# An S5 scan unit in two pieces between gate merges, and the second state input half a down projection later, in a fused gMLP and S5 block on eight cores

### What does this kernel compute?

```python
xn = rmsnorm(h, norm_gain)
u_a, v_a, z_a, x_b, z_b, g_a, g_b = split(xn @ w_in)
# branch A
y_a = gelu(u_a) * (tril(W_s) layernorm(gelu(v_a)) + b_s)      # chunks of 128 positions
y_a = (y_a * silu(z_a)) @ w_a_down
# branch B: diagonal complex state space, h_t = Abar h_{t-1} + Bbar u_t
y_b = Re(C h) + D * x_b
p, q = split(gelu(y_b) @ w_glu)
y_b = (p * sigmoid(q) * silu(z_b)) @ w_b_down
# merge
h = h + (sigmoid(g_a) * y_a + sigmoid(g_b) * y_b) @ w_out
out = rmsnorm(h, final_gain)
```

### Which lines change?

The unit of the second half is cut in two functions, `unit_sums` (the first four instructions with their waits) and `unit_scan` (the scans with theirs). In the first half they stand behind one another as before. In the second half VectorE's order after ad1 becomes: sums 4; merges of ad2; scans 4, sums 5; merges of ad3; scans 5; merges of ad4; sums 6; merges of ad5; scans 6, sums 7; merges of ad6; scans 7; merges of ad7. On TensorE `states(3)` stands behind m = 22, the first of ad4's two tiles, instead of ahead of it.

```diff
-                if m == 21:
+                if m == 22:
                     pe.wait_ge(dve_scan, 8 * st + 6)
                     states(3)
...
-            def unit(u):
+            def unit_sums(u):
                 G = u % 4
                 n = 8 * st + u
                 a, b = unit_in(u), unit_buf(u)
...
                 dve.tensor_tensor(out=a[:, :, 1, :], in0=a[:, :, 1, :], in1=b[:, :, 0, :], op=ALU.subtract).then_inc(dve_gi, 1)
+
+            def unit_scan(u):
+                G = u % 4
+                n = 8 * st + u
+                a, b = unit_in(u), unit_buf(u)
                 dve.wait_ge(dve_gi, 2 * (n + 1))
...
             for u in range(4):
-                unit(u)
+                unit_sums(u)
+                unit_scan(u)
...
-                    if h == 1 and 1 <= ct < 5:
-                        unit(3 + ct)
+                    if h == 1:
+                        if ct in (2, 3, 5, 6):
+                            unit_scan((4, 5, 6, 7)[(2, 3, 5, 6).index(ct)])
+                        if ct in (1, 2, 4, 5):
+                            unit_sums((4, 5, 6, 7)[(1, 2, 4, 5).index(ct)])
```

### What does the profiler show before the change?

The page is one execution under the profiler, slowest core; times in us unless marked ns, Lnnn a source line. Parts: engine busy times, 40 slices in busy tenths (PEclk is TensorE's granted clock), DMA queues, the critical chain, the costliest instruction groups (busy, mean ns, idle before and its releaser), DMA issues.

```text
span 2436.5 us, 43650 instructions; the slowest of 8 cores (2424.1 to 2436.5 us)
## 1 busy us (share of the span) xinstructions
PE 2153.1 (88%) x14948; PEld 1012.5 (42%) x14948; DVE 1318.1 (54%) x2166; ACT 788.5 (32%) x1178; POOL 902.6 (37%) x968
## 2 busy tenths in 40 slices
PE   1000899999999999999999999999999999999997
PEld 0000344444444444444544444444444444444443
DVE  6600637374566647374646556473646565473743
ACT  1000252235313552235323541245223541244223
POOL 3000322345152723255053615164154515173244
PEclk6555899999999999999999999999999999999998
DMA  9997415364335724373424623382435533361412
GB/s 136 121 126 161 148 43 145 103 213 122 100 92 154 236 56 136 96 233 105 131 84 152 216 87 97 112 255 65 148 96 169 176 89 105 113 191 53 131 53 95
DMA packets 81685, 313.28 MB, mean 129 GB/s; under 512 B 9728, under 2 KB 9728, under 8 KB 80896
## 3 DMA queue, kind: packets, MB, share of 16 engines
q1 hardware_dynamic: 51264, 186.71, 24.4%
q10 hardware_dynamic: 28800, 104.87, 15.3%
q0 software_dynamic: 1408, 18.91, 7.0%
HBM read 295.74 MB, written 52.46 MB: 143 GB/s over the span
## 4 chain that ended last, share of the span: by engine, by line
PE 82%; DVE 7%; another core or an unknown queue 4%; DMA 3%; issue 1%; ACTq 1%; POOL 1%; ACT 1%; DVEq 0%; POOLq 0%; SPq 0%
PE ps L285 49%; PE ps L365 9%; PE ps L291 9%; PE ps L458 8%; DVE s5b L865 2%; PE ps L317 2%; DMA xin<-x 2%; PE ps L323 2%; PE ps L301 1%; PE ps L308 1%; DVE ps L853 1%; ACTq L467 1%; DVE s5b L851 1%; DVE ring L665 1%
## 5 line engine op out<-in xcount | busy, mean ns | idle before, releaser
L285 PE MATMUL ps<-xnT,ring 128*128 128x512 bf16 x5120 | 1153.7, 380 | 153.2 <-DVE xnT L832 153.0
L285 PEld LDWEIGHTS ps<-xnT,ring 128*128 128x128 bf16 x5120 | 495.0, 98 | 734.7 <-issue 157.5
L551 ACT ACTIVATE gate<-ps 128x512 bf16<-128x512 f32 x384 | 228.6, 597 | 679.4 <-PE ps L285 673.6
L1027 POOL TENSOR_TENSOR s5b<-s5b,EC 128x1024 f32<-128x1024 f32 x64 | 150.5, 2352 | 454.0 <-DVE s5b L865 451.7
L285 PE MATMUL ps<-gusz,ring 128*128 128x512 bf16 x1024 | 233.4, 381 | 20.7 <-DVE vn L928 20.7
L365 PE MATMUL ps<-wvo,xnT 128*128 128x512 bf16 x1024 | 231.6, 379 | 0.0
L458 PE MATMUL ps<-wvo,vn 128*128 128x512 bf16 x1024 | 222.3, 379 | 0.0
L865 DVE TENSOR_TENSOR_SCAN s5b<-RHO,carry,ps 128x128 f32<-128x128 f32 x512 | 197.1, 458 | 11.4 <-DVE ps L856 11.4
L906 DVE BATCH_NORM_STATS2 bn<-ps 128x6 f32<-128x512 f32 x64 | 44.7, 699 | 291.9 <-ACT ps L584 289.2
L832 DVE SCALAR_TENSOR_TENSOR xnT<-s5b,gn,rs_bc 128x1024 bf16<-128x1024 f32 x64 | 116.3, 1839 | 146.0 <-DMA rs_bc<-rsd 130.3
L285 PEld LDWEIGHTS ps<-gusz,ring 128*128 128x128 bf16 x1024 | 97.8, 98 | 142.8 <-issue 30.8
(11 more groups left out here) (115 smaller groups left out, 2277.7 us busy)
## 6 DMA issues: line engine op xcount, KB each, us to landing
ring<-wsc SPq DMA_DIRECT2D x224, 512.0 KB, 4.3
xin<-x ACTq DMA_DIRECT2D x128, 512.0 KB, 5.7
s5b<-xT ACTq DMA_DIRECT2D x64, 512.0 KB, 6.0
wvo<-wsc SPq DMA_DIRECT2D x64, 512.0 KB, 7.6
y<-xin SPq DMA_DIRECT2D x64, 512.0 KB, 5.0
wsc<-wblk POOLq DMA_DIRECT2D x36, 512.0 KB, 84.1
rs_bc<-rsd ACTq DMA_DIRECT2D x8, 512.0 KB, 7.7
gate<-par SPq DMA_DIRECT2D x1, 550.0 KB, 3.8
```

Of the source, the lines that this page charges most:

```text
L285: ins = pe.matmul(bank(bk), lhsT=w[:, 256 * k + o:256 * k + o + 128], rhs=rhs[:, k, 512 * h:512 * h + 512], start=(k == 0), stop=(k == 7))
L551: act.activation(out=out, in_=bank(bk), func=func, scale=scale).then_inc(kind_act, 1)
L1027: pool.tensor_tensor(out=a, in0=b, in1=ecb, op=ALU.mult).then_inc(pool_u1, 1)
```

### How fast was the old version?

| | us |
|---|---|
| median of 3 runs | 2431.92 |
| lowest and highest run | 2428.57, 2433.67 |
| the profiled execution | 2438.11 |
| its span on the slowest core (core 3) | 2436.5 |
| spans of the 8 cores | 2424.1 to 2436.5 |
| TensorE busy | 2153.1 (88%) |
| VectorE busy | 1318.1 (54%) |
| ScalarE busy | 788.5 (32%) |
| POOL busy | 902.6 (37%) |
| a steady stage | 269.5 |

### Faster or slower?

The edit saved 0.99% of the run time.

The changed kernel takes 2407.18 us (median of 5 runs, 2404.61 to 2409.38), the kernel before 2431.92 in the three runs shown ahead of the prediction (2431.28 with a fourth). The ratio is 0.9901, with a 95% interval of 0.9885 to 0.9917: 1.0% faster. The prediction was 2411.7 us, in a range of 2406.5 to 2419.5. In some executions the cores of one die run at a lower granted clock and take longer, and the medians and ratios of this document leave those out.

A forecast was written before the change was run, and what follows sets the result against it. TensorE was taken as the bound, so only its waits could be won: -2.93 us a stage for two stalls, +0.4 for a new wait, -20.2 over eight stages, from 2431.92 to 2411.7 us, range 2406.5 to 2419.5.

The forecast's parts named there:

- Bound: TensorE, busy 266.88 of 269.45 us of a steady stage; with the same matmuls, time falls only by what it waits.
- The stalls at ad5 and ad6: TensorE's waits for merges at m = 26 (1.65 us) and m = 30 (1.25) both go: 2.90 a stage, 23.4 in all.
- the 0.17 us filled: VectorE's idle time between a unit's sums and scans, 0.17 us, which merges placed there would fill.
- the period of 8.30 us: VectorE's sums, scans and pair of merges in the kernel before, against 6.91 us for TensorE's four tiles in that time.
- The new wait at states(3): TensorE behind m = 22 waits for scans(5): 0.4 us a stage taken, bounds 0 and 1.1.
- The weighed rule: Skill's rule that each VectorE instruction waits for an empty pipe; by it the states(3) wait would be near 0.6 us.
- 4.0 us of cover: Time between the end of POOL's unit 7 unrotation and s5_out(1): shrinks from 13.8 us to 4.0 but holds.
- the rival's sign: TensorE waits at L317 on POOL, s5_out(1) waiting for unit 7's unrotation; that rival, 2432 us, had chance 0.03.
- m = 34: Closest point after m = 30, 1.2 us to spare; a wait here would suit the partial rival, about 2422, chance 0.07.
- the stage's end: Residual adds move with TensorE's output projection and cost nothing; the add is done 2.4 us ahead of TensorE's need.
- The slower rival: Sums(5) held beside POOL's unit 4 unrotation, wait at states(3) 4.1 us, kernel 2441.3; chance 0.04.
- the turning point of 2.93 us: Wait at states(3) per stage beyond which the changed kernel would be slower than the kernel before.

The follow-up runs named there:

- the fourth experiment: Kernel before with units whole, unit 6 behind the merges of ad4 and unit 7 behind those of ad5, states(3) unmoved: ratio 0.9907 to the kernel before.
- the second: Kernel before with only states(3) moved behind m = 22, whole units where they stood: ratio 1.0068 to the kernel before.
- the third experiment: Changed kernel with states(3) back behind m = 21, so only the units split: 2433.68 us against 2443.06 for the kernel before, ratio 0.9974.
- the sixth experiment: Changed kernel with one more VectorE copy, some 0.60 us, ahead of scans(5), states(3) behind m = 22: 2427.60 us, ratio 0.9937 to the kernel before.

### Why the prediction came out as it did

- *Bound.* TensorE pays for its own waits only: right. The two stalls read as 23.4 us in eight stages; the stages became 2.85 us shorter, 22.8 in all. The time came out at 2407.18, below the 2408.5 of no wait at all, so it lies in the range only by the 2 us that were added for the scatter of runs: the size of the time was in part luck, the place and the cause of the gain were not.
- *The stalls at ad5 and ad6.* Both gone, as forecast. The cause is that units 6 and 7 stand ahead of the merges of ad4 and ad5, which free the banks; the fourth experiment gets the gain with whole units, and the second enlarges the first stall by moving the state inputs alone. The prediction gave the split some credit for its own sake (the 0.17 us filled, the period of 8.30 us), which the fourth run does not bear out: the merges of ad4 and ad5 in time are enough.
- *The new wait at states(3).* This step failed in its size: 0.4 us a stage forecast, 0.02 at most measured, which is 3 us of the 4.5 by which the time was missed. Two terms were off. The handoff was taken from merges to large tiles (0.35 to 0.50); from scans to state matmuls it is 0.14 in the third experiment and at most 0.15 in the changed kernel. And sums(5) took 3.85 us from their start to that of the merges (943.43 less 939.58), 0.11 less than the 3.96 that I had, so scans(5) ended 13.77 us behind the start of m = 15 instead of 13.88. Together 13.91, and TensorE was ready at 13.91. The lower bound that I gave, zero, was the value. The rest of the 4.5 us, 1.5, is less than the changed kernel's runs differ among themselves (4.8); the setup, which varies by more, may be in it, which no run shows.
- *The weighed rule.* After the last sum the merges start 0.60 us behind it (942.83 to 943.43), though it lasts 0.69. So an independent instruction does overlap its tail, and the scans, which wait for the sums, started 0.86 behind the last one in the kernel before (0.69 and 0.17 idle): 0.26 us saved, not 0.17. The Trainium skill, "VectorE: DVE Perf Modes", section "The DRAIN you can't avoid", has the next instruction wait until the pipe is empty, but adds that one which is not held starts earlier. The prediction took only the first half; the trace, with the merges ahead of the sum's printed end, agrees with the second.
- *POOL.* 4.0 us of cover forecast, 4.2 measured. POOL's first GLU product starts 0.86 us behind its last unrotation (0.6 forecast). No core's list of waits has an entry on POOL at L317, which was the rival's sign, nor on the merges, so not at m = 34. As for the stage's end, one core of the 8 waited once, 1.9 us at L285 for a residual add (L891); the slowest core did not.
- *The slower rival.* Sums(5) ran beside POOL's unrotation of unit 4 at their usual length (L851 1.20 us, L853 1.23), so its price never arose. That delay there is paid in full, the sixth experiment shows for 0.60 us; a wait near the turning point of 2.93 us no run tried. What the prediction lacked is that a long stall can have a second price: in the second experiment one of 3 us cost clock besides in 45 of 64 cases, 1.7 us each.

### What carries over to other kernels?

Where the bound engine waits for a buffer, look at what stands in the program ahead of the instruction that frees it, and above all for work that itself waits for the bound engine: put the freeing instruction first. Shorter pieces are the second means, not the first. Price a wait with the handoff of the same pair of instructions, and place a dependent step one tile behind the point at which it is just in time; here that cost nothing and took in 0.6 us of delay.

### What did the runs show of the hardware?

After an idle time of about 3.06 us (second experiment) TensorE came back at the lower of its two clock levels in 45 of 64 cases, 8 stages on 8 cores. On the core shown the granted clock was 0.57 over the next 4 us, and the next 16 matmuls took 1.7 us more, as in most of the cases (1.3 to 2.9 over all). The repeated changed kernel shows the same behind a wait of 3.74 us (granted 0.50 over the four matmuls behind it, core 4). After the 128 stalls of 1.1 to 1.5 us of the kernel before it never did: the next 16 matmuls took 3.44 to 3.46 us each time. At what idle time between these the lower clock begins, and why 19 of the 64 cases escaped it, no run tells.

The handoff from VectorE to TensorE depends on who hands to whom: counted from a merge's end, 0.68 us behind its start, mostly 0.34 us to a tile of 128-row weights (12 of 16 waits of the kernel before on core 3, the other four 0.43 to 0.51), 0.14 from the last scan to a state matmul with 32-row weights. Whether the sender or the receiver makes the difference, no run tells.
